# Gate pieces spread over nine chunks, the last two weight pieces in plain float32, the layer norm twelve pieces later

## The chip, the cores and the metric

The kernel runs on the eight cores of one Trainium2 chip. Each core runs the same program on its own share of the frames, and no core talks to another. The metric is the device time of the slowest core, in microseconds (us).

## What is computed

One encoder layer for two request groups that share one set of weights, a prompt of 512 frames and a stream of 64 new frames over 1024 cached ones. Everything is float32.

```python
mod = silu(c) @ w_ada + b_ada                    # 2048 x 6144
shift, scale, gate = split(mod, 3)
h = rmsnorm(x, norm_g) * (1 + scale) + shift
q, k, v, f_logit, g_a, glu_in, g_b, m_a, m_b = split(h @ w_in)
attn = forgetting_attention(rmsnorm(q), rmsnorm(k), v, log_sigmoid(f_logit + b_f))   # 8 heads of 128
y_a = attn * silu(g_a)
u = ga_lin * sigmoid(ga_gate)                    # the two halves of glu_in
cv = depthwise_causal_conv31(u) + conv_b
y_b = silu(layernorm(cv, ln_g, ln_b)) * silu(g_b)
merged = sigmoid(m_a) * (y_a @ w_oa) + sigmoid(m_b) * (y_b @ w_ob)
x = x + gate * (merged @ w_out)
```

## The kernel before

Each core owns up to 74 frames and keeps a window of 512. Nearly all its time goes by one list, STREAM, of 338 weight pieces. A piece is 128 rows of 1024 float32 numbers (512 KB; the 16 "kv0" pieces are a little smaller). SyncE (SP in the rows) loads the pieces in the order of the list into a ring of 12 slots, w_raw, and loads a piece into a slot only when the piece 12 earlier has been used.

To multiply float32 numbers in three fast passes, a piece is split: ScalarE (ACT) copies it to w_hi, rounded to the type fp32r (line 719), VectorE (DVE) takes w_raw minus w_hi into w_lo, in the slot of the raw piece (line 929), and TensorE (PE) multiplies hi by hi, hi by lo and lo by hi. Two kinds of piece are not split: "ada" pieces (the shift and scale part of w_ada), which TensorE takes as they are, and the 32 "gate" pieces (the gate part of w_ada), which VectorE multiplies by silu(c) and adds up in gate_acc (line 942); TensorE does nothing with those.

The list: 64 ada pieces with the 16 kv0 pieces among them; chunk q 0; then nine chunks of eight pieces (ga 0, gl 0, gg 0, q 1, ga 1, gl 1, gg 1, gb 0, gb 1), each mixed with two "kv" pieces of 24 matmuls and some gate pieces; then the merge chunks ma 0, mb 0, ma 1, mb 1 and so on to mb 3; then the pieces of w_oa and w_ob ("pa", "pb"), and 32 pieces of w_out ("out"). A chunk piece, a pa, pb or out piece is six matmuls of 512 columns. The function mixed(kv, own, n) puts n gate pieces into a chunk.

Smaller steps hang on the list by number. make_plan writes them with at(engine, n, step): engine runs the step after piece n (TensorE) or before it prepares the next piece (the others). begins and follows find such an n from an estimate of TensorE's time. VectorE and ScalarE prepare piece n + 4 at step n in the merge chunks and later, up to 7 split pieces ahead before. Each engine runs its steps and pieces in program order, so that a step that waits holds up the pieces behind it. The steps that matter here:

- the convolution: GpSimd (POOL) multiplies by the taps and adds (lines 689 and 695), 31 of each for each half of the channels; the second half starts after chunk gg 1 (step conv_in 1 on VectorE).
- the layer norm's chain: channel_tiles 0 (VectorE, line 1169, waits for the convolution), channel_sum 0 (TensorE, line 1355), centre (VectorE), ln_square (ScalarE), channel_tiles 1, channel_sum 1, ln_root and ln_silu (ScalarE), ln_scale and conv_branch (VectorE), conv_high and conv_low, which give yb_hi and yb_lo for the pb pieces.
- merge, turn_merged, merged_high, merged_low: the merged rows, turned and split, the left side of w_out's matmuls.
- residual j (VectorE, lines 1214 and 1217): multiplies a finished 512 columns by the gate and adds x.

Of the kernel before, what the change touches and what calls it, by code (L numbers as in the profile page):

```python
# [27 lines left out]
ACT = mybir.ActivationFunctionType  # L28
# [3 lines left out]
P = 128  # L32
# [63 lines left out]
def make_plan():  # L96
# [30 lines left out]

    stream += chunk("q", 0)
    later_keys = HEADS0 + 1
    for own, (h, v), n in ((("ga", 0), (3, 1), 4), (("gl", 0), (4, 0), 4), (("gg", 0), (4, 1), 4),  # L130
                           (("q", 1), (5, 0), 4), (("ga", 1), (5, 1), 4), (("gl", 1), (6, 0), 4),
                           (("gg", 1), (6, 1), 4), (("gb", 0), (7, 0), 4), (("gb", 1), (7, 1), 0)):
        stream += mixed(key_value(h, v), chunk(*own), n)
    stream += [u for c in range(KT // HC) for name in ("ma", "mb") for u in chunk(name, c)]
    stream += [(name, j, r) for j in range(KT // HC) for name in ("pa", "pb") for r in range(H // CK)]
# [142 lines left out]
    pe(n, 0.5, "turn_attended")  # L278
    at("act", n + 1, "attended_high")
    at("dve", begins(1, n), "attended_low")  # L280
    n = where["chunk", "ma", 1, 5]
    at("dve", n, "channel_tiles", 0)
    n = follows(4, n)
    pe(n, 0.2, "channel_sum", 0)
# [32 lines left out]
STREAM, PLAN = make_plan()  # L317
STEPS = len(STREAM) + 2
RAW_ONLY = ("ada", "gate")
SPLIT = {}  # L320
for _n, _u in enumerate(STREAM):
    if _u[0] not in RAW_ONLY:
        SPLIT[_n] = len(SPLIT)
WHERE = {u: n for n, u in enumerate(STREAM)}
KV0_PIECES = [n for n, u in enumerate(STREAM) if u[0] == "kv0"]
FIRST = KV0_PIECES[-1] + 1
# [19 lines left out]

def multiplied(n):

    return SPLIT[n] + 1


def chunk_done(name, c):
# [3 lines left out]
def build(nc, a, o):  # L356
    ctx = ExitStack()
    with ctx:
# [10 lines left out]
        def sb(name, shape, dt=F32):  # L369
            n = 4  # L370
            for s in shape[1:]:
                n *= s
            return place(name, shape, room(n), dt)
# [116 lines left out]
        def sem(name):  # L490
# [213 lines left out]
        def _(act):  # L704
# [65 lines left out]
            def stage(what, *arg):  # L770
# [132 lines left out]
                if what == "merged_high":  # L903
                    j, = arg
                    act.wait_ge(mg_turned, j + 1)
                    act.activation(mg_hi[:, HC * j:HC * (j + 1)].rearrange("p j q -> p (j q)"), ps[:, B_SC + j % 2, 0:HC * OWN], ACT.Copy).then_inc(mg_hi_ready, 1)

            for n in range(FIRST, STEPS):
                for s in PLAN["act"].get(n, []):
# [319 lines left out]
        def _(pe):  # L1229
# [218 lines left out]

            def piece(n):
                kind, *arg = STREAM[n]  # L1450
                pe.wait_ge(lo_ready, SPLIT[n] + 1)
                if kind == "kv":

                    h, v, r = arg
                    if r == 0 and (h, v) == (HEADS0, 1):
                        pe.wait_ge(k0_kept, HEADS0)
                    elif r == 0:
                        pe.wait_ge(kv_kept, 2 * (h - HEADS0) + v)
                    for kk in range(KV_K):
                        k = KV_K * r + kk  # L1460
                        for m, (w, x) in enumerate(keys_first(n)):
                            mm = pe.matmul(ps[:, B_KV], w[:, P * kk:P * (kk + 1)], x[:, k], start=(k == 0 and m == 0), stop=(k == KT - 1 and m == 2))  # L1462
                if kind == "chunk":

                    name, c, q = arg
                    first = EXT0 if name in ("gl", "gg") else OWN0
                    if q == 0:
                        i = CHUNKS.index((name, c))
                        last = [p for p in range(i) if chunk_bank(*CHUNKS[p]) == chunk_bank(name, c)]
                        if not last:  # L1470

                            pe.wait_ge(*((k0_kept, 1), (v0_kept, 1), (kv_kept, 2 * (H - HEADS0)))[chunk_bank(name, c)])
                        elif last[-1] < GATED:

                            pe.wait_ge(chunk_read, last[-1] + (2 if CHUNKS[last[-1]][0] == "gl" else 1))
                        else:
                            pe.wait_ge(m_ready, last[-1] - GATED + 1)
                    for kk in range(CK):
                        k = CK * q + kk
                        for m, (x, w) in enumerate(frames_first(n, (h_hi, h_lo))):  # L1480
                            mm = pe.matmul(ps[0:WIN - first, chunk_bank(name, c)], x[:, k, first:WIN], w[:, CW * kk:CW * (kk + 1)],  # L1481
                                           start=(k == 0 and m == 0), stop=(k == KT - 1 and m == 2))
                if kind in ("pa", "pb"):

                    j, r = arg
                    b = kind == "pb"
                    if r == 0:
                        if j == 0:
                            pe.wait_ge(m_ready, 2 * KT // HC - 2 + b)
                            pe.wait_ge(yb_lo_ready if b else ya_lo_ready, 1)  # L1490
                        if j == 1:
                            pe.wait_ge(m_ready, 2 * KT // HC)
                        if j >= 2:
                            pe.wait_ge(m_evac, 2 * (j - 1))
                    for kk in range(CK):
                        k = CK * r + kk
                        for m, (x, w) in enumerate(frames_first(n, (yb_hi, yb_lo) if b else (ya_hi, ya_lo))):
                            mm = pe.matmul(ps[0:OWN, 2 * (j % 2) + b], x[:, k], w[:, CW * kk:CW * (kk + 1)],  # L1498
                                           start=(k == 0 and m == 0), stop=(k == H - 1 and m == 2))
                if kind == "out":  # L1500
                    j, q = arg
                    if j < 2:
                        pe.wait_ge(mg_lo_ready, CK * q // HC + 1)
                    if q == 0 and j < 2:
                        pe.wait_ge(gate_ready, KT // HC)
                    if q == 0 and j >= 2:
                        pe.wait_ge(y_mult, j - 1)
                    for kk in range(CK):
                        k = CK * q + kk
                        for m, (x, w) in enumerate(frames_first(n, (mg_hi, mg_lo))):  # L1510
                            mm = pe.matmul(ps[0:OWN, B_F + j % 2], x[:, k], w[:, CW * kk:CW * (kk + 1)],  # L1511
                                           start=(k == 0 and m == 0), stop=(k == KT - 1 and m == 2))
                mm.then_inc(w_used, 1)

            for n in range(FIRST, STEPS):
                if n in SPLIT:
                    piece(n)
                for s in PLAN["pe"].get(n, []):
                    stage(*s)
# [119 lines left out]
```

## Time and profile before

| | us |
|---|---|
| median of 3 runs | 638.08 (637.81 to 664.14) |
| the profiled execution | 639.1 |
| its span, slowest core (core 1) | 637.4 |
| outside the span | 1.7 |
| spans of the other cores | 630.1 to 637.1 |
| TensorE busy, slowest core | 593.2 (93%) |
| DMA queue q1, share of 16 engines | 95.1% |

A row of engine time is busy time. Matmuls are pipelined, so the row of one matmul (390 ns) is longer than the step from one to the next, and a window in which TensorE is always busy says only that it never ran dry.

### The profile page before, as it was taken

The numbers are of one execution on the slowest core, as the hardware profiler recorded it, in microseconds if no ns is written. First come the engines' busy times: TensorE is split into PE (matmuls) and PEld (weight loads), VectorE is DVE, ScalarE is ACT, GpSimd is POOL, SyncE is SP. The second block draws the span as 40 slices with busy tenths as digits, with TensorE's granted clock in tenths as the row PEclk, the third lists the DMA queues.
The fourth block names the chain that finished last, engine by engine and source line by source line (L and its number), as shares of the span: only waits on it lengthen the run. The fifth ranks groups of instructions, "written<-read, shape, count | busy, mean of one in ns | idle before, by whom it ended". The sixth has DMA issues, their size and how long they took to land.

```text
span 637.4 us, 8524 instructions; the slowest of 8 cores (630.1 to 637.4 us)
## 1 busy us (share of the span) xinstructions
PE 593.2 (93%) x3146; PEld 398.9 (63%) x3146; DVE 473.8 (74%) x498; ACT 369.2 (58%) x467; POOL 184.5 (29%) x147
## 2 busy tenths in 40 slices
PE   6469899999999999999999999999989999899986
PEld 4137666668576777776777777765555565556553
DVE  3523333347688777789999987977977887999786
ACT  5423333337666746474755637667658976676663
POOL 2000000000000000099999909999920002000000
PEclk9769999999999999999999999999989999799999
DMA  8999999999999999999999999979979999999991
GB/s 240 315 339 318 323 321 333 321 323 333 324 291 303 274 325 290 330 279 324 274 309 302 313 301 302 296 244 273 323 231 314 339 339 310 326 345 314 342 317 63
DMA packets 56937, 192.53 MB, mean 302 GB/s; under 512 B 9966, under 2 KB 10350, under 8 KB 56383
## 3 DMA queue, kind: packets, MB, share of 16 engines
q1 hardware_dynamic: 56896, 191.99, 95.1%
q8 instruction: 25, 0.41, 0.3%
q14 instruction: 16, 0.13, 0.1%
HBM read 190.62 MB, written 1.34 MB: 301 GB/s over the span
## 4 chain that ended last, share of the span: by engine, by line
PE 52%; DMA 24%; POOL 13%; DVE 5%; ACT 3%; SPq 2%; issue 1%; POOLq 0%; ACTq 0%; DVEq 0%
DMA w_raw<-in_w 20%; PE ps L1481 19%; PE ps L1462 11%; POOL acc L695 7%; POOL taps L689 6%; PE ps L1498 5%; PE ps L1292 5%; DVE w_lo L929 2%; DMA x_t<-in_x 2%; PE ps L1511 2%; PE ps L1399 2%; PE ps L1418 2%; PE ps L1263 2%; ACT w_hi L719 2%; DMA past_k<-in_past_k 1%
## 5 line engine op out<-in xcount | busy, mean ns | idle before, releaser
L929 DVE TENSOR_TENSOR w_lo<-w_raw,w_hi 128x1024 fp32r<-128x1024 f32 (+1 forms) x242 | 320.7, 1354 | 72.5 <-ACT w_hi L719 71.8
L719 ACT ACTIVATE w_hi<-w_raw 128x1024 fp32r<-128x1024 f32 (+1 forms) x242 | 248.1, 1048 | 131.2 <-DMA w_raw<-in_w 86.9
L689 POOL TENSOR_TENSOR taps<-ext,conv_w 128x296 f32<-128x296 f32 x62 | 80.4, 1298 | 285.0 <-DVE ext L1100 280.5
L1481 PE MATMUL ps<-w_hi,h_hi 128*74 128x512 f32 (+1 forms) x288 | 116.3, 404 | 2.6 <-DVE w_lo L929 2.5
L1481 PE MATMUL ps<-w_lo,h_hi 128*74 128x512 f32 (+1 forms) x288 | 113.6, 394 | 0.0
L1481 PE MATMUL ps<-w_hi,h_lo 128*74 128x512 f32 (+1 forms) x288 | 113.3, 393 | 0.0
L695 POOL TENSOR_TENSOR acc<-taps,acc 128x296 f32<-128x296 f32 x58 | 93.7, 1616 | 0.0
L1481 PEld LDWEIGHTS ps<-w_hi,h_hi 128*74 128x74 f32 (+1 forms) x288 | 43.1, 150 | 29.1 <-DVE w_lo L929 8.5
L1481 PEld LDWEIGHTS ps<-w_lo,h_hi 128*74 128x74 f32 (+1 forms) x288 | 43.0, 149 | 23.8 <-issue 0.5
L1462 PE MATMUL ps<-h_hi,w_hi 128*128 128x512 f32 x144 | 56.6, 393 | 0.0
L1462 PE MATMUL ps<-h_hi,w_lo 128*128 128x512 f32 x144 | 56.2, 390 | 0.0
L1462 PE MATMUL ps<-h_lo,w_hi 128*128 128x512 f32 x144 | 56.0, 389 | 0.0
L1481 PEld LDWEIGHTS ps<-w_hi,h_lo 128*74 128x74 f32 (+1 forms) x288 | 43.2, 150 | 20.0 <-issue 0.4
L1292 PE MATMUL ps<-h_hi,w_hi 128*128 128x512 f32 x112 | 46.0, 411 | 0.0
L942 DVE SCALAR_TENSOR_TENSOR gate_acc<-w_raw,c_silu,gate_acc 128x1024 f32<-128x1024 f32 x30 | 45.1, 1503 | 0.0
L1263 PE MATMUL ps<-w_raw,c_pad 128*32 128x256 f32 x512 | 37.7, 423 | 8.0 <-DMA w_raw<-in_w 7.9
L1292 PE MATMUL ps<-h_hi,w_lo 128*128 128x512 f32 x112 | 43.9, 392 | 0.0
L1292 PE MATMUL ps<-h_lo,w_hi 128*128 128x512 f32 x112 | 43.7, 390 | 0.0
L757 ACT ACTIVATE x_t<-x_t,shift_s,scale_c 128x448 f32<-128x448 f32 x16 | 12.1, 754 | 44.8 <-DVE scale_c L993 44.8
L971 DVE TENSOR_TENSOR h_lo<-x_t,h_hi 128x512 fp32r<-128x512 f32 x16 | 11.0, 688 | 35.1 <-PE ps L1302 32.7
L1263 PEld LDWEIGHTS ps<-w_raw,c_pad 128*32 128x32 f32 x512 | 15.6, 118 | 28.8 <-DMA w_raw<-in_w 16.4
L1462 PEld LDWEIGHTS ps<-h_hi,w_hi 128*128 128x128 f32 x144 | 27.0, 188 | 5.9
(193 smaller groups left out, 749.0 us busy)
## 6 DMA issues: line engine op xcount, KB each, us to landing
w_raw<-in_w SPq DMA_DIRECT2D x322, 512.0 KB, 9.1
w_raw<-in_w_kv SPq DMA_DIRECT2D x16, 448.0 KB, 10.9
past_v<-in_past_v SPq DMA_DIRECT2D x8, 576.0 KB, 6.6
x_t<-in_x SPq DMA_DIRECT2D x4, 1024.0 KB, 11.0
past_k<-in_past_k SPq DMA_DIRECT2D x8, 512.0 KB, 8.3
x_own<-in_x_own SPq DMA_DIRECT2D x4, 128.0 KB
out_y<-y_out SPq DMA_DIRECT2D x4, 128.0 KB
ext<-in_state SPq DMA_DIRECT2D x1, 416.0 KB, 11.4
```

What stands on the lines that cost most here:

```text
L689: pool.tensor_tensor(taps[:, w % 2], ext[:, four, w:w + OWN], conv_w[:, four, w:w + 1].broadcast_to([P, HC, OWN]), ALU.mult).then_inc(conv ...
L695: pool.tensor_tensor(acc[:] if w < W else cv[:, four], taps[:, (w - 1) % 2], acc[:] if w > 1 else conv_w[:, four, W:W + 1].broadcast_to([P ...
L719: act.activation(w_hi[:, s % PARTS, 0:w], w_raw[:, n % RING, 0:w], ACT.Copy).then_inc(hi_ready, 1)
L929: dve.tensor_tensor(w_lo[:, n % RING, 0:w], w_raw[:, n % RING, 0:w], w_hi[:, s % PARTS, 0:w].bitcast(F32), ALU.subtract).then_inc(lo_ready, 1)
L942: ins = dve.scalar_tensor_tensor(out=dst, in0=w_raw[:, n % RING], scalar=c_silu[:, k:k + 1], in1=dst, op0=ALU.mult, op1=ALU.add)
L1263: mm = pe.matmul(ps[TC * j:TC * (j + 1), B_SS, 0:2 * P], c_pad[:, CK * q + kk], w_raw[:, n % RING, 2 * P * j:2 * P * (j + 1)], start=(q == ...
L1292: mm = pe.matmul(ps[:, j], w[:, P * j:P * (j + 1)], x[:, k], start=(k == 0 and m == 0), stop=(k == KT - 1 and m == 2))
L1399: mm = pe.matmul(ps[0:OWN, b, 0:n], qn[:, t], past_k[:, at - WIN:at - WIN + n] if at else kn[:], start=False, stop=True)
L1418: mm = pe.matmul(ps[0:OWN, B_AV, 0:P], p_t[0:n, j], v_tok[:, j] if j < ST else past_v[0:n, j - ST], start=(j == 0), stop=(j == KEY_T - 1))
L1462: mm = pe.matmul(ps[:, B_KV], w[:, P * kk:P * (kk + 1)], x[:, k], start=(k == 0 and m == 0), stop=(k == KT - 1 and m == 2))
L1481: mm = pe.matmul(ps[0:WIN - first, chunk_bank(name, c)], x[:, k, first:WIN], w[:, CW * kk:CW * (kk + 1)], start=(k == 0 and m == 0), stop= ...
L1498: mm = pe.matmul(ps[0:OWN, 2 * (j % 2) + b], x[:, k], w[:, CW * kk:CW * (kk + 1)], start=(k == 0 and m == 0), stop=(k == H - 1 and m == 2))
```

## The change

Three edits.

1. The number of gate pieces in the nine chunks was 4, 4, 4, 4, 4, 4, 4, 4, 0 and is 2, 3, 4, 4, 4, 4, 4, 4, 3. There are 32 both times. Inside the nine chunks the other pieces move up by as many places as gate pieces left from ahead of them (two or three); from piece 209 on the list is as it was.
2. The layer norm's chain starts at piece ma 2, 1 (number 243) and not at ma 1, 5 (number 231), twelve pieces later; its other steps follow by the same estimates. The step conv_low moves from piece 254 to 267. The pieces pb that need it begin at 278.
3. The last two pieces of w_out (numbers 336 and 337) are not split. TensorE multiplies them as they landed, in plain float32, by mg_f, a float32 copy of the last 512 merged channels. ScalarE makes mg_f right after merged_high 3, and waits for merged_low 3 first.

```diff
-    for own, (h, v), n in ((("ga", 0), (3, 1), 4), (("gl", 0), (4, 0), 4), (("gg", 0), (4, 1), 4),
+    for own, (h, v), n in ((("ga", 0), (3, 1), 2), (("gl", 0), (4, 0), 3), (("gg", 0), (4, 1), 4),
                            (("q", 1), (5, 0), 4), (("ga", 1), (5, 1), 4), (("gl", 1), (6, 0), 4),
-                           (("gg", 1), (6, 1), 4), (("gb", 0), (7, 0), 4), (("gb", 1), (7, 1), 0)):
+                           (("gg", 1), (6, 1), 4), (("gb", 0), (7, 0), 4), (("gb", 1), (7, 1), 3)):
...
-    n = where["chunk", "ma", 1, 5]
+    n = where["chunk", "ma", 2, 1]
     at("dve", n, "channel_tiles", 0)
...
+UNSPLIT = (len(STREAM) - 2, len(STREAM) - 1)
+USED, SPLIT = {}, {}
 for _n, _u in enumerate(STREAM):
     if _u[0] not in RAW_ONLY:
-        SPLIT[_n] = len(SPLIT)
+        USED[_n] = len(USED)
+        if _n not in UNSPLIT:
+            SPLIT[_n] = len(SPLIT)
...
+        mg_f = sb("mg_f", [P, HC, OWN])
...
                     act.activation(mg_hi[:, HC * j:HC * (j + 1)].rearrange("p j q -> p (j q)"), ps[:, B_SC + j % 2, 0:HC * OWN], ACT.Copy).then_inc(mg_hi_ready, 1)
+                    if j == KT // HC - 1:
+                        act.wait_ge(mg_lo_ready, j + 1)
+                        act.activation(mg_f[:].rearrange("p j q -> p (j q)"), ps[:, B_SC + j % 2, 0:HC * OWN], ACT.Copy).then_inc(mg_f_ready, 1)
...
-                pe.wait_ge(lo_ready, SPLIT[n] + 1)
+                if n in SPLIT:
+                    pe.wait_ge(lo_ready, SPLIT[n] + 1)
+                else:
+                    pe.wait_ge(*slot_landed(n))
+                    pe.wait_ge(mg_f_ready, 1)
...
+                        else:
+                            mm = pe.matmul(ps[0:OWN, B_F + j % 2], mg_f[:, k - KT + HC], w_raw[:, n % RING, CW * kk:CW * (kk + 1)],
+                                           start=False, stop=(k == KT - 1))
```

Where the instructions stand. First VectorE around the start of the layer norm, before: ch_sum is channel_tiles, ya_lo the low part of the attention's result, cv the convolved channels.

```order
L1159 SCALAR_TENSOR_TENSOR y_a<-ps,stat_inv,y_a 74x128
L929 TENSOR_TENSOR w_lo<-w_raw,w_hi 128x1024
L1169 TENSOR_REDUCE ch_sum<-cv 128x74
L929 TENSOR_TENSOR w_lo<-w_raw,w_hi 128x1024 x3
L1162 TENSOR_TENSOR ya_lo<-ps,ya_hi 128x592
L1172 TENSOR_SCALAR mu<-ps 128x74
L1174 TENSOR_TENSOR cv<-cv,mu 128x592
L929 TENSOR_TENSOR w_lo<-w_raw,w_hi 128x1024 x5
```

And the same place on VectorE in the changed kernel (its lines are numbered 8 higher here):

```order
L1167 SCALAR_TENSOR_TENSOR y_a<-ps,stat_inv,y_a 74x128
L937 TENSOR_TENSOR w_lo<-w_raw,w_hi 128x1024 x4
L1170 TENSOR_TENSOR ya_lo<-ps,ya_hi 128x592
L937 TENSOR_TENSOR w_lo<-w_raw,w_hi 128x1024 x10
L1177 TENSOR_REDUCE ch_sum<-cv 128x74
L937 TENSOR_TENSOR w_lo<-w_raw,w_hi 128x1024 x4
L1180 TENSOR_SCALAR mu<-ps 128x74
L1182 TENSOR_TENSOR cv<-cv,mu 128x592
```

One piece was prepared between the last attention row and ch_sum, and now fourteen are. Next ScalarE at the second half of the chain, before: rs_c is ln_root, cv is ln_silu, m_sig a sigmoid of a merge chunk.

```order
L710 ACT_TABLE_LOAD
L888 ACTIVATE rs_c<-ps,eps_c 128x74
L890 ACTIVATE rs_c<-rs_c 128x74
L719 ACTIVATE w_hi<-w_raw 128x1024 x4
L710 ACT_TABLE_LOAD
L895 ACTIVATE cv<-cv,ln_gb 128x74 x8
L719 ACTIVATE w_hi<-w_raw 128x1024 x3
L710 ACT_TABLE_LOAD
L824 ACTIVATE m_sig<-ps 74x512
```

And ScalarE in the changed kernel:

```order
L715 ACT_TABLE_LOAD
L893 ACTIVATE rs_c<-ps,eps_c 128x74
L895 ACTIVATE rs_c<-rs_c 128x74
L724 ACTIVATE w_hi<-w_raw 128x1024 x2
L715 ACT_TABLE_LOAD
L829 ACTIVATE m_sig<-ps 74x512
L724 ACTIVATE w_hi<-w_raw 128x1024 x2
L715 ACT_TABLE_LOAD
L900 ACTIVATE cv<-cv,ln_gb 128x74 x8
L724 ACTIVATE w_hi<-w_raw 128x1024 x6
L715 ACT_TABLE_LOAD
L829 ACTIVATE m_sig<-ps 74x512
```

A sigmoid now falls between ln_root and ln_silu, so that there are four table loads in the place of three. Last VectorE at the end of the program, before:

```order
L929 TENSOR_TENSOR w_lo<-w_raw,w_hi 128x1024 x8
L1214 TENSOR_TENSOR y_gated<-ps,gate_row 74x512
L1217 TENSOR_TENSOR y_out<-y_gated,x_own 74x512
L929 TENSOR_TENSOR w_lo<-w_raw,w_hi 128x1024 x4
L1214 TENSOR_TENSOR y_gated<-ps,gate_row 74x512
L1217 TENSOR_TENSOR y_out<-y_gated,x_own 74x512
```

And VectorE at the end of the changed kernel:

```order
L937 TENSOR_TENSOR w_lo<-w_raw,w_hi 128x1024 x8
L1222 TENSOR_TENSOR y_gated<-ps,gate_row 74x512
L1225 TENSOR_TENSOR y_out<-y_gated,x_own 74x512
L937 TENSOR_TENSOR w_lo<-w_raw,w_hi 128x1024 x2
L1222 TENSOR_TENSOR y_gated<-ps,gate_row 74x512
L1225 TENSOR_TENSOR y_out<-y_gated,x_own 74x512
```

Two splits are left behind residual 2, where four stood.

## Rows read from the trace of the kernel before

**Rows 1.** The page, part 2: the span in 40 slices of 15.9 us.

```profile
POOL 2000000000000000099999909999920002000000
DMA  8999999999999999999999999979979999999991
GB/s 240 315 339 318 323 321 333 321 323 333 324 291 303 274 325 290 330 279 324 274 309 302 313 301 302 296 244 273 323 231 314 339 339 310 326 345 314 342 317 63
```

**Rows 2.** Windows of 20 us: early in the mixed chunks, and at their end.

```profile
180.00:200.00 20.00, 20.00 (x103) 14.65 (x101) 17.16 (x22) 13.55 (x19) 0.00 (x0) 1.00 0.99 294
400.00:420.00 20.00, 20.00 (x92) 14.26 (x91) 18.22 (x14) 14.20 (x17) 19.45 (x14) 1.00 0.92 292
420.00:440.00 20.00, 20.00 (x94) 12.89 (x93) 15.81 (x13) 9.55 (x12) 19.37 (x17) 1.00 0.85 227
```

**Rows 3.** Timeline from 461 us: start, duration, engine, line, operation, [idle before].

```profile
461.63 1.45 DVE L929 TENSOR_TENSOR w_lo<-w_raw,w_hi 128x1024 fp32r<-128x1024 f32 x1
...
464.24 0.39 PE L1481 MATMUL ps<-w_lo,h_hi 128*74 128x512 f32 x1
...
466.29 1.18 DVE L1169 TENSOR_REDUCE ch_sum<-cv 128x74 f32<-128x592 f32 x1 [3.21 <-POOL cv L695]
...
467.52 0.55 PE L1355 MATMUL ps<-ch_sum,ones 128*128 128x74 f32 x2 [2.89 <-DVE ch_sum L1169]
...
467.81 0.69 PE L1481 MATMUL ps<-w_hi,h_hi 128*74 128x512 f32 x1
...
471.22 0.39 PE L1481 MATMUL ps<-w_lo,h_hi 128*74 128x512 f32 x1
```

**Rows 4.** Windows of 5 us around it: length, busy PE, PEld, DVE, ACT, POOL, PEclk, DMA share, GB/s.

```profile
465.00:470.00 5.00, 2.48 (x7) 1.58 (x8) 3.71 (x4) 2.25 (x3) 1.11 (x2) 0.77 0.66 224
470.00:475.00 5.00, 5.00 (x21) 3.17 (x20) 4.97 (x7) 2.46 (x3) 0.00 (x0) 0.89 0.53 126
...
480.00:485.00 5.00, 5.00 (x24) 3.22 (x23) 3.94 (x5) 4.45 (x7) 0.00 (x0) 1.00 0.92 299
```

**Rows 5.** Groups by form on DVE: w_lo in 440 to 462 us and 467 to 485 us; gates in 383 to 400.

```profile
L929 DVE TENSOR_TENSOR w_lo<-w_raw,w_hi 128x1024 fp32r<-128x1024 f32 x13 | 21.5, 1713 | 2.8 <-ACT w_hi L719 2.8
...
L929 DVE TENSOR_TENSOR w_lo<-w_raw,w_hi 128x1024 fp32r<-128x1024 f32 x13 | 15.1, 1217 | 1.1 <-ACT w_hi L719 1.1
...
L942 DVE SCALAR_TENSOR_TENSOR gate_acc<-w_raw,c_silu,gate_acc 128x1024 f32<-128x1024 f32 x2 | 3.7, 1842 | 0.0
```

**Rows 6.** Waits in 410 to 456 us: total, times, longest.

```profile
DVE w_lo L929 <- ACT w_hi L719: 6.5, 3, 2.8
```

**Rows 7.** Timeline of ACT from 480 us.

```profile
480.49 0.59 ACT L824 ACTIVATE m_sig<-ps 74x512 f32<-74x512 f32 x1 [1.56 <-PE ps L1481]
...
483.87 3.89 ACT L719 ACTIVATE w_hi<-w_raw 128x1024 fp32r<-128x1024 f32 x4
487.77 1.28 ACT L710 ACT_TABLE_LOAD   x1
489.07 2.83 ACT L895 ACTIVATE cv<-cv,ln_gb 128x74 f32<-128x74 f32 x8
```

**Rows 8.** The chain that ended last, core 1, at its end: start, duration, what.

```profile
623.57 0.06 DVE w_lo L929
...
624.71 0.69 DVE y_gated L1214
...
626.11 1.15 DVE w_lo L929
...
627.30 5.77 PE ps L1511 x24
```

**Rows 9.** The same chain at 554 us: one float32 matmul of 512 columns (recorded as two).

```profile
554.14 0.86 PE ps L1437 x2
```

**Rows 10.** Timeline of ACT and DVE from 592 us.

```profile
594.26 0.46 DVE L1204 TENSOR_TENSOR mg_lo<-ps,mg_hi 128x296 fp32r<-128x296 f32 x1
...
597.21 1.06 ACT L719 ACTIVATE w_hi<-w_raw 128x1024 fp32r<-128x1024 f32 x1 [1.21 <-DMA w_raw<-in_w]
```

More of the change, by code:

```diff
@@ L319 @@
 RAW_ONLY = ("ada", "gate")
-SPLIT = {}
+UNSPLIT = (len(STREAM) - 2, len(STREAM) - 1)
+USED, SPLIT = {}, {}
 for _n, _u in enumerate(STREAM):
     if _u[0] not in RAW_ONLY:
-        SPLIT[_n] = len(SPLIT)
+        USED[_n] = len(USED)
+        if _n not in UNSPLIT:
+            SPLIT[_n] = len(SPLIT)
 WHERE = {u: n for n, u in enumerate(STREAM)}
@@ L347, in multiplied @@
 def multiplied(n):
-    return SPLIT[n] + 1
+    return USED[n] + 1
 def chunk_done(name, c):
@@ L531, in build @@
         yb_hi_ready, yb_lo_ready = sem("yb_hi_ready"), sem("yb_lo_ready")
+        mg_f_ready = sem("mg_f_ready")
         m_evac, mg_ready, mg_turned, mg_hi_ready, mg_lo_ready, y_mult, y_ready = (
@@ L1509, in piece @@
                         k = CK * q + kk
-                        for m, (x, w) in enumerate(frames_first(n, (mg_hi, mg_lo))):
-                            mm = pe.matmul(ps[0:OWN, B_F + j % 2], x[:, k], w[:, CW * kk:CW * (kk + 1)],
-                                           start=(k == 0 and m == 0), stop=(k == KT - 1 and m == 2))
+                        if n in SPLIT:
+                            for m, (x, w) in enumerate(frames_first(n, (mg_hi, mg_lo))):
+                                mm = pe.matmul(ps[0:OWN, B_F + j % 2], x[:, k], w[:, CW * kk:CW * (kk + 1)],
+                                               start=(k == 0 and m == 0), stop=(k == KT - 1 and m == 2))
+                        else:
+                            mm = pe.matmul(ps[0:OWN, B_F + j % 2], mg_f[:, k - KT + HC], w_raw[:, n % RING, CW * kk:CW * (kk + 1)],
+                                           start=False, stop=(k == KT - 1))
                 mm.then_inc(w_used, 1)
             for n in range(FIRST, STEPS):
-                if n in SPLIT:
+                if n in USED:
                     piece(n)
```

## The prediction

> **What bounds the kernel now.** I read the page's 40 slices first [rows 1]. The DMA row stands at 9 nearly throughout; only two slices fall to 7, those from 414 us and from 462 us. The POOL row, which is the convolution, ends in the second. So the first question is what the transfers wait for. Two stretches answer differently.
>
> In the mixed chunks TensorE is the bound. From 180 to 200 us and again from 400 to 440 us it is busy 20.00 of 20 us, while the DMA share is 0.99, then 0.92 and 0.85 [rows 2]: the ring is full and the next load waits until TensorE frees a slot. One piece takes 512 KB at 327 GB/s, the mean of the nine slices from the 31st on [rows 1], 1.60 us of transfer. A chunk piece takes TensorE 6 x 0.24 = 1.44 us (24 matmuls in 5.77 us [rows 8]), a kv piece four times that and a gate piece nothing. In the merge chunks there are only chunk pieces, so TensorE asks for one every 1.44 us and gets one every 1.60 us, and from there to the end every microsecond in which the DMA engines idle is lost.
>
> It is lost once, at 463 to 485 us. The timeline shows it [rows 3]: VectorE ends a w_lo at 461.63 + 1.45 = 463.08 us, then sits in channel_tiles 0 for 3.21 us until GpSimd has finished the convolution. TensorE has run its pieces by 464.24 + 0.24 us and stands at channel_sum 0 for 2.89 us, although the next piece is ready. When it goes on, eight matmuls take from 467.81 to 471.22 us, 0.43 us each and not 0.24: the granted clock fell to its lower level, 1.2 GHz, after that idle time (0.77 in the mean of the window [rows 4]). No slot is freed meanwhile, and the DMA share drops to 0.66, 0.53 and, two windows on, 0.92 [rows 4].
>
> **The layer norm's chain, twelve pieces later.** Removed: the wait. GpSimd's end does not move, since the convolution starts off a step of TensorE that is bound by TensorE, and gate pieces are no work of TensorE. VectorE reaches channel_tiles 0 at the earliest 12 x 1.44 = 17 us after 463 us, at 480 us; the convolution ends at 466.3 us. The slack is 14 us, so the wait goes completely.
>
> What is it worth? By the transfers: 5 x (0.34 + 0.47 + 0.08) = 4.45 us of DMA idle time [rows 4]. By TensorE: it would have gone on at 464.5 us and been at its ninth matmul by 466.4 us, where it was at 471.2 us; the 0.3 us of channel_sum it still has to do: 4.5 us. VectorE must keep it fed: until 466.3 us it makes a w_lo in 1.71 us beside GpSimd, after that in 1.22 us [rows 5]. With one piece ready at 463.1 us, the next are ready at 464.8 and 466.5 us, and TensorE wants them at 465.9 and 467.4 us: no new gap. The two prices agree; the end is tied to the transfers, so I take **4.5 us**. The bounds: 3.2 us (VectorE's own wait, if the clock's loss comes back elsewhere) and 5.0 us, if the smaller dips around it go too.
>
> Added there: nothing on VectorE or TensorE, whose steps are the same ones later. ScalarE gets a fourth table load between ln_root and the sigmoid behind conv_high, 1.28 us [rows 7]. The stretch holds then 4 x 1.28 us of loads, 2.83 us of ln_silu, and four small steps (ln_root, two sigmoids, conv_high) at about the 0.59 us of a sigmoid, 10.3 us in all, and ten w_hi at 0.97 us [rows 7]: 20.0 us, against 16.0 us in which ten pieces land. ScalarE ends 4.0 us late. What hides it: w_lo is made four pieces ahead of TensorE (5.8 us), slots of the ring hold more than landing pieces, and a late TensorE costs the transfers nothing as long as some of the 12 slots are still open to them. If that cover is gone it costs up to 4.0 us (a rival, below). I take 0.
>
> The table load itself is a point where rule and row part. The row has 1.28 us for the load and the next ACTIVATE right behind it (487.77 + 1.28, then 489.07 us) [rows 7]. The Trainium skill, page "ScalarE: Activation LUTs", section "What ACT_TABLE_LOAD costs", gives some 2.66 us for every switch, load and drain. By that page the added switch is 2.7 us and not 1.3 us, and the four loads together 5.5 us longer than I have them, which by itself would more than double ScalarE's lateness. This trace does not show the second half, and the sum keeps to the row.
>
> **The gate pieces.** Three leave the first two chunks and go to the last. Early, TensorE never ran dry [rows 2], and a piece that isn't there saves it nothing: gain 0, at most the few tenths of small gaps. Late, three more pieces take 3 x 1.60 = 4.8 us of transfer. The idle DMA time of 400 to 440 us is 20 x (0.08 + 0.15) = 4.6 us [rows 2], made of just this: the ring was full. By piece 210 both kernels have loaded the same pieces up to slot 222, so that the backlog with which the merge chunks begin is the same within 0.2 us. VectorE gets 3 x 1.84 = 5.5 us of multiplies beside GpSimd [rows 5], and waits there 6.5 us for ScalarE, which is itself ahead [rows 6]. SyncE issues the same loads, only in another order; the stores and the past_k and past_v loads stay at the same neighbours. Sum 0. Without that cover it costs the 5.5 us.
>
> **The last two pieces in float32.** Removed: two w_hi and two w_lo. They are on no path: the chain's end [rows 8] goes w_lo of piece 333 (623.57 us), residual 2 (624.71 us, 1.4 us), w_lo of 334 (ends 627.26 us), and then 24 matmuls of TensorE without a break, 5.77 us. The splits of 336 and 337 run beside that. Added: the two pieces cost 4 float32 matmuls of 0.86 us [rows 9], 3.44 us, instead of 12 x 0.24 = 2.88 us: **0.6 us longer**, all of it on the path. Were instead the last landing the bound, the edit would save 1.06 + 1.22 us and cost 0.3 us. The Trainium skill, page "FP8 and Floating Point Precision", section "TensorE Precision Notes", has true float32 as four passes. By four passes at this case's 0.24 us the two pieces take 3.84 us, 1.0 us longer and not 0.6; the row is of the same shape and decides.
>
> mg_f makes ScalarE wait for mg_lo, which came at 594.26 + 0.46 us, and copy for 0.4 us; some 1.8 us of w_hi are pushed back. But two pieces later ScalarE waits 1.21 us for a landing anyhow [rows 10]: 0.
>
> **Sum.** 639.1 - 4.5 + 0.6 = 635.2 us for a profiled execution. That one stood 1.0 us above the median of before, so the median is 638.08 - 3.9 = **634.2 us**. A measurement of this kernel tells about 2% (13 us) from no change, and this is well inside.
>
> **Rivals.**
> - Only part of the 4.5 us reaches the end, 635.8 to 638 us: the merges make VectorE nearly the bound late on (w_lo 1.22 us [rows 5], and four merge steps for every eight pieces). For it: TensorE's small waits for w_lo at the end. Against: all shift together. 0.20.
> - Slower than before: ScalarE's burst is paid in full. It decides where TensorE's lateness at piece 266 isn't made up (0.16 us a piece) over the 70 pieces to the end, 634.2 + 4.0 = 638.2 us, and with one more fall of the clock after a wait like that of rows 3 (8 x 0.2 us) 639.8 us. For: before, the chain ran with more pieces landed ahead. Against: 70 x 0.16 us is 11 us. The 2.66 us a switch of the Trainium skill, page "ScalarE: Activation LUTs", would make it likelier. The row speaks against that. 0.12.
> - Last landing bounds the tail, so that the float32 pieces help by 2.0 us: 638.08 - 4.5 - 2.0 = 631.6 us. Against: residual 2 stands between on this core [rows 8]. 0.09.
> - The gate pieces miss their cover on VectorE, +5.5 us: 639.7 us. 0.05.
> - The wait isn't removed but changes place (channel_sum 0 or the pb pieces wait now): 638.08 + 0.6 = 638.7 us. yb_lo stands at piece 267, 11 pieces ahead of its use, 17 us. 0.04.
> - The forecast, 632.5 to 635.8 us: 0.50.
>
> **How the numbers follow.** The range takes the forecast, the partial gain and the tail case, and the lower part of the slower ones: 631.5 to 638.4 us, leaving some 0.2 outside. Faster by over 2% would need 625.3 us, which no case gives: 0.01. Slower by over 2%, 650.8 us: 0.01. Within: 0.98.
>
> **What would show it.** Right: no wait of ch_sum for cv; DMA share 0.95 or more in every 5 us window from 440 to 610 us; granted clock 1.00 at 465 to 475 us; w_lo of the last DMA pieces some 4.5 us earlier; four float32 matmuls of 3.4 us at the end; DMA share in 420 to 440 us up to some 0.95. Wrong: TensorE waits of several us for w_lo between 495 and 530 us, a DMA share below 0.9 there, or waits at 420 to 440 us behind gate_acc.

## The result, and the profile after

| | before | changed |
|---|---|---|
| median, us | 638.08 | 634.89 (633.21 to 636.94, 7 runs) |
| ratio, 95% interval | 1 | 0.9948 (0.9931 to 0.9965) |
| ratio measured once more, beside other kernels on one chip | 1 | 0.9927 (0.9902 to 0.9951) |
| profiled execution, us | 639.1 | 636.4 |
| span of the slowest core, us | 637.4 (core 1) | 634.7 (core 2) |

The changed kernel is 3.3 us faster by the first measurement (2.2 to 4.4 us) and 4.7 us by the second (3.1 to 6.3 us), each worked out as the ratio's distance from 1 times 638 us. The forecast of 3.9 us lies in both. The kernel before has medians of 635.7, 638.1 and 643.4 us on different chips, 1.2% apart, so that below only ratios to it on the same chip are compared. Some executions, like the 664.14 us of the first table, are in a slower state of the chip, and the ratios leave them out.

First the page of the changed kernel, core 2, the two rows that matter of [rows 1].

```profile
POOL 2000000000000000079999906999993000300000
DMA  8999999999998799999999999999999999999992
```

The two sevens of the DMA row at 414 and 462 us are gone. A new dip stands at 190 to 222 us, where gate pieces were taken out. And the POOL row goes on a slice longer than before: on this core the convolution ends in the slice from 476 us.

The windows answer to [rows 2] and [rows 4]; the columns are those of [rows 4].

```profile
420.00:440.00 20.00, 19.63 (x91) 13.04 (x90) 19.35 (x15) 14.16 (x16) 19.45 (x15) 1.00 0.99 302
...
440.00:445.00 5.00, 5.00 (x24) 3.15 (x23) 3.87 (x5) 4.97 (x7) 4.92 (x4) 1.00 0.86 270
...
450.00:455.00 5.00, 5.00 (x23) 3.08 (x22) 5.00 (x5) 4.07 (x6) 4.92 (x4) 1.00 0.91 318
...
465.00:470.00 5.00, 5.00 (x24) 3.14 (x23) 5.00 (x4) 4.80 (x6) 4.92 (x3) 1.00 1.00 356
470.00:475.00 5.00, 4.85 (x21) 2.65 (x20) 5.00 (x5) 4.13 (x6) 4.84 (x4) 1.00 1.03 314
...
510.00:515.00 5.00, 1.98 (x9) 1.04 (x8) 1.65 (x2) 5.00 (x10) 0.00 (x0) 0.89 1.00 330
515.00:520.00 5.00, 5.00 (x13) 2.89 (x12) 5.00 (x6) 4.33 (x5) 0.00 (x0) 0.50 1.00 352
```

Where the DMA share was 0.66 and 0.53 it is 1.00 and 1.03, and the granted clock stays at 1.00. VectorE, the third busy number, is now occupied 19.35 of 20 us at 420 to 440, and 15.81 before [rows 2]. New is the stretch from 510 us: TensorE is busy only 1.98 of 5 us, and in the next window the granted clock is 0.50, the lower of its two levels, with 13 matmuls where 24 fit. The DMA share beside it is 1.00 both times. This is the longest such wait of the eight cores, the others have 2.2 to 2.5 us. The waits between 495 and 545 us name the cause:

```profile
DVE w_lo L937 <- ACT w_hi L724: 6.6, 4, 3.7
...
PE ps L1493 <- DVE w_lo L937: 3.0, 1, 3.0
```

ScalarE's own timeline there (start, duration) shows what keeps it from w_hi, three of the four table loads among it (the fourth is at 518 us).

```profile
500.61 1.28 ACT L715 ACT_TABLE_LOAD   x1
...
504.45 1.28 ACT L715 ACT_TABLE_LOAD   x1
505.74 0.59 ACT L829 ACTIVATE m_sig<-ps 74x512 f32<-74x512 f32 x1
506.24 1.99 ACT L724 ACTIVATE w_hi<-w_raw 128x1024 fp32r<-128x1024 f32 x2
508.25 1.28 ACT L715 ACT_TABLE_LOAD   x1
509.54 2.83 ACT L900 ACTIVATE cv<-cv,ln_gb 128x74 f32<-128x74 f32 x8
```

Between 508.25 and 512.27 us it makes no w_hi, VectorE then waits 3.7 us and TensorE 3.0 us.

Now the convolution and its reader, first before (core 1), then changed (core 2). A row has the shortest, median and longest duration in ns and then the first and last start; the last start is that of the second half of the channels, whose first operation is the acc from conv_w and whose last one is cv.

```profile
L695 POOL TENSOR_TENSOR acc<-taps,conv_w x2: 684/684/685, 271.1 to 383.3; 128x296 f32<-128x296 f32 x2
L695 POOL TENSOR_TENSOR cv<-taps,acc x2: 808/1217/1626, 364.4 to 465.4; 128x296 f32<-128x296 f32 x2
```

```profile
L700 POOL TENSOR_TENSOR acc<-taps,conv_w x2: 682/684/685, 274.4 to 387.7; 128x296 f32<-128x296 f32 x2
L700 POOL TENSOR_TENSOR cv<-taps,acc x2: 1618/1620/1622, 364.2 to 480.6; 128x296 f32<-128x296 f32 x2
```

```profile
L1177 DVE TENSOR_REDUCE ch_sum<-cv x1: 1262/1262/1262, 485.4 to 485.4; 128x74 f32<-128x592 f32 x1
```

The second half now runs from 387.7 to 480.6 + 1.6 = 482.2 us, 94.5 us. Before, on core 1, it ran from 383.3 to 465.4 + 0.8 = 466.2 us, 82.9 us, and 82.9 to 83.1 us on the other cores. In the changed kernel VectorE comes to channel_tiles 0 at 485.4 us without a wait. On core 0 the end is at 476.6 and the start of channel_tiles 0 at 479.9 us. The wait of [rows 3] is gone on all cores, but there are 3.2 to 5.6 us of room left on the eight cores, not 14.

Last the chain that ended last, which answers to [rows 8].

```profile
617.90 1.07 ACT w_hi L724
...
621.36 0.69 DVE y_gated L1222
622.76 1.14 DVE w_lo L937
623.94 3.02 PE ps L1524 x12
626.96 3.45 PE ps L1527 x8
```

It goes through the same steps, residual 2 ahead of the w_lo of piece 334, but it begins one piece earlier: the w_hi of 617.90 us is that of piece 332. Like with like is piece 333. Its w_hi on the slowest core, before and now:

```profile
622.47 1.06 ACT L719 ACTIVATE w_hi<-w_raw 128x1024 fp32r<-128x1024 f32 x1 [0.95 <-DMA w_raw<-in_w]
```

```profile
619.12 1.06 ACT L724 ACTIVATE w_hi<-w_raw 128x1024 fp32r<-128x1024 f32 x1 [0.16 <-DMA w_raw<-in_w]
```

That is 3.3 us earlier; as the mean of the eight cores of the two executions it is 5.2 us. At the end TensorE takes 3.02 + 3.45 = 6.47 us where it took 5.77, 0.7 us more, which leaves 2.7 us between the two spans.

### The profile page after: what moved, and what is told of

The parts are those of the page before. It is cut to its first block, busy times and chain, and to the rows that moved or that the text cites. A ratio compares the mean times of both kernels' runs of the same rounds, so it can differ in the third digit from the quotient of the medians.

```text
span 634.7 us, 8514 instructions; the slowest of 8 cores (627.2 to 634.7 us)
## 1 busy us (share of the span) xinstructions
PE 593.4 (94%) x3142; PEld 399.6 (63%) x3142; DVE 471.4 (74%) x496; ACT 366.7 (58%) x467; POOL 193.1 (30%) x147
## 4 chain that ended last, share of the span: by engine, by line
PE 54%; DMA 21%; DVE 12%; SPq 5%; ACT 4%; issue 3%; ACTq 0%; DVEq 0%
DMA w_raw<-in_w 20%; PE ps L1493 19%; PE ps L1474 13%; DVE w_lo L937 10%; PE ps L1510 4%; PE ps L1524 4%; PE ps L1300 4%; PE ps L1426 2%; PE ps L1407 2%; SPq L577 2%; ACT w_hi L724 2%; SPq L628 2%; PE ps L1271 2%; DMA past_k<-in_past_k 2%; ACT L715 1%
## 5 line engine op out<-in xcount | busy, mean ns | idle before, releaser
L724 ACT ACTIVATE w_hi<-w_raw 128x1024 fp32r<-128x1024 f32 (+1 forms) x240 | 243.9, 1046 | 126.2 <-DMA w_raw<-in_w 86.4
L694 POOL TENSOR_TENSOR taps<-ext,conv_w 128x296 f32<-128x296 f32 x62 | 83.9, 1355 | 292.9 <-DVE ext L1108 288.4
L1493 PE MATMUL ps<-w_hi,h_lo 128*74 128x512 f32 (+1 forms) x288 | 114.6, 398 | 0.0
L700 POOL TENSOR_TENSOR acc<-taps,acc 128x296 f32<-128x296 f32 x58 | 97.4, 1679 | 0.0
L1271 PEld LDWEIGHTS ps<-w_raw,c_pad 128*32 128x32 f32 x512 | 15.9, 120 | 28.3 <-DMA w_raw<-in_w 15.6
```

Source lines behind the costliest of these rows:

```text
L694: pool.tensor_tensor(taps[:, w % 2], ext[:, four, w:w + OWN], conv_w[:, four, w:w + 1].broadcast_to([P, HC, OWN]), ALU.mult).then_inc(conv ...
L700: pool.tensor_tensor(acc[:] if w < W else cv[:, four], taps[:, (w - 1) % 2], acc[:] if w > 1 else conv_w[:, four, W:W + 1].broadcast_to([P ...
L724: act.activation(w_hi[:, s % PARTS, 0:w], w_raw[:, n % RING, 0:w], ACT.Copy).then_inc(hi_ready, 1)
L1271: mm = pe.matmul(ps[TC * j:TC * (j + 1), B_SS, 0:2 * P], c_pad[:, CK * q + kk], w_raw[:, n % RING, 2 * P * j:2 * P * (j + 1)], start=(q == ...
```

## How GpSimd and VectorE slow each other

The late end of the convolution has a cause that the kernel before shows as well. First its VectorE, then its GpSimd, from the timeline of core 1.

```profile
426.14 1.85 DVE L929 TENSOR_TENSOR w_lo<-w_raw,w_hi 128x1024 fp32r<-128x1024 f32 x1
430.14 3.44 DVE L929 TENSOR_TENSOR w_lo<-w_raw,w_hi 128x1024 fp32r<-128x1024 f32 x2 [2.15 <-ACT w_hi L719]
```

```profile
426.99 1.55 POOL L689 TENSOR_TENSOR taps<-ext,conv_w 128x296 f32<-128x296 f32 x1
428.50 0.82 POOL L695 TENSOR_TENSOR acc<-taps,acc 128x296 f32<-128x296 f32 x1
429.40 0.69 POOL L689 TENSOR_TENSOR taps<-ext,conv_w 128x296 f32<-128x296 f32 x1
430.05 0.83 POOL L695 TENSOR_TENSOR acc<-taps,acc 128x296 f32<-128x296 f32 x1
430.96 1.55 POOL L689 TENSOR_TENSOR taps<-ext,conv_w 128x296 f32<-128x296 f32 x1
```

While VectorE is idle (427.99 to 430.14 us) a taps takes 0.69 and an acc 0.82 us; beside a w_lo the taps takes 1.55 us, and an acc 1.8 (below). In the changed kernel VectorE has no idle time from 450 us to the end of the convolution, and both engines fall into step (core 2):

```profile
450.83 11.84 DVE L937 TENSOR_TENSOR w_lo<-w_raw,w_hi 128x1024 fp32r<-128x1024 f32 x7
```

```profile
451.35 1.81 POOL L700 TENSOR_TENSOR acc<-taps,acc 128x296 f32<-128x296 f32 x1
453.24 1.55 POOL L694 TENSOR_TENSOR taps<-ext,conv_w 128x296 f32<-128x296 f32 x1
454.75 1.81 POOL L700 TENSOR_TENSOR acc<-taps,acc 128x296 f32<-128x296 f32 x1
```

Two w_lo's take 2 x 1.69 = 3.4 us, and one taps with one acc takes 454.75 - 451.35 = 3.4 us. Alone they would be 2 x 1.22 = 2.4 [rows 5] and 1.5 us, 3.9 us one behind the other. So they run nearly in turns: more work of this kind on VectorE takes GpSimd's time as well.

The Trainium skill, page "SBUF — State Buffer", section "Who interferes with whom", says that a VectorE instruction with two inputs in SBUF contends with a GpSimd instruction that reads SBUF. The Trainium skill, page "SBUF — State Buffer", section "Summary: rules for kernel authors", says of such a pair that the second one to issue fully blocks until the first finishes. The trace agrees that they take turns: 3.4 us for the four, and 2.4 us would do if they ran side by side. Strictly one behind the other they would need 3.9 us, so that the measured time is a little under full blocking.

## The experiments

Twelve more runs were made, the last of them the changed kernel again. All ratios are to the kernel before.

**The chain alone.** All pieces split, the gate pieces where they were.

```diff
-    n = where["chunk", "ma", 1, 5]
+    n = where["chunk", "ma", 2, 1]
```

> The kernel before with one edit: the layer norm's chain starts at piece 243 and not at 231. The prediction's theory: VectorE's wait for the convolution (3.2 us) and TensorE's wait behind it (2.9 us) go, the convolution ends where it did (466 to 470 us on the cores), and the time falls by 4.5 us, to 633.6 us (ratio 0.993). Rival 1, only part of it reaches the end: 634.6 to 637 us. Rival 2, ScalarE's crowded stretch at 500 to 520 us is paid: 638 us or more, with a DMA share under 0.95 there. A third one, from the changed kernel's trace, where the convolution ended at 475 to 482 us: if VectorE's freedom from the wait is what slows GpSimd, it ends some 5 us later here too; if the gate pieces do it, it ends at 466 to 471 us.

Measured: 0.9939 (0.9916 to 0.9962), 3.9 us less (2.4 to 5.4). This holds the 4.5 us of the prediction and also a part of them. No wait for cv on any core. The convolution and ch_sum on core 0:

```profile
L695 POOL TENSOR_TENSOR acc<-taps,conv_w x2: 682/684/685, 275.5 to 387.7; 128x296 f32<-128x296 f32 x2
L695 POOL TENSOR_TENSOR cv<-taps,acc x2: 1632/1633/1634, 369.1 to 472.0; 128x296 f32<-128x296 f32 x2
```

```profile
L1169 DVE TENSOR_REDUCE ch_sum<-cv x1: 1232/1232/1232, 483.7 to 483.7; 128x74 f32<-128x592 f32 x1
```

The second half takes from 387.7 to 473.6 us, 85.9 us and not 82.9 (85.6 to 85.9 us on the eight cores). What differs beside it is that VectorE no longer stands still for 3.2 us at its end. The room before ch_sum is 10 us.

**The gate pieces alone.**

```diff
-    ... (("ga", 0), (3, 1), 4), (("gl", 0), (4, 0), 4), ... (("gb", 1), (7, 1), 0)
+    ... (("ga", 0), (3, 1), 2), (("gl", 0), (4, 0), 3), ... (("gb", 1), (7, 1), 3)
```

> The kernel before with one edit: the gate pieces are 2, 3, six fours and 3. The prediction's theory (nothing, since VectorE has idle time for three more multiplies and GpSimd's end does not move): 638.1 us, ratio 1.000, VectorE's wait for the convolution stays at 3.2 us. The rival, from the changed kernel's trace: the three multiplies fill the idle time in which GpSimd ran fast (0.69 and 0.83 us an operation there, 1.55 and 1.80 us beside a busy VectorE), the convolution ends 5 to 9 us later, and since channel_tiles 0 is where it was, VectorE waits 6 to 9 us for it and not 3.2: 641 to 644 us, ratio 1.005 to 1.009.

Measured: 1.0057 (1.0035 to 1.0079), 3.6 us more. The rival was right. The waits of core 7 at 455 to 485 us, and its windows:

```profile
DVE ch_sum L1169 <- POOL cv L695: 6.3, 1, 6.3
PE ps L1355 <- DVE ch_sum L1169: 5.9, 1, 5.9
```

```profile
470.00:475.00 5.00, 0.00 (x0) 0.00 (x0) 0.92 (x1) 1.89 (x3) 3.75 (x6) 0.96 0.79 301
475.00:480.00 5.00, 4.70 (x12) 2.96 (x13) 4.97 (x7) 0.00 (x0) 0.00 (x0) 0.50 0.02 3
480.00:485.00 5.00, 5.00 (x20) 3.04 (x19) 5.00 (x6) 4.68 (x6) 0.00 (x0) 0.86 0.59 196
```

The second half of the convolution takes 85.7 us on this core (388.3 to 474.0) and 85.7 to 86.1 on the eight. VectorE waits 6.3 to 7.8 us on the eight cores and waited 3.2. For five microseconds the DMA engines move nothing (share 0.02): in these three windows they are idle for 5 x (0.21 + 0.98 + 0.41) = 8.0 us where it was 4.45. A second thing is new: TensorE waits once for VectorE between 406 and 436 us, for the rows that it turns (tile nat), 0.3 to 1.9 us on the eight cores, and in the kernel before it never does.

**The multiplies taken out again.** Is it the multiplies or the loads? The gate pieces as in the run above, but of the last three VectorE multiplies 8 columns.

```diff
+                cut = 8 if i >= len(GATES) - 3 else UW
+                dst = gate_acc[:, UW * half:UW * half + cut]
```

> The kernel with the gate pieces alone moved (2, 3, six fours and 3), but of the last three gate pieces VectorE multiplies 8 columns of 1024; the pieces are loaded as before, and the rest of their product is left out. If VectorE's multiplies slowed the convolution, its end goes back to 466 to 470 us, VectorE's wait to some 3.2 us, and the time to 638 us, ratio 1.000. If the three loads or the other order did it, nothing changes: wait 6 to 8 us, ratio 1.006.

Measured: 1.0004 (0.9987 to 1.0021). On core 1 the second half runs from 382.8 to 465.8 us, 83.0 us, as before. So it is VectorE's three multiplies that cost the 3.6 us. They could do so through the convolution or through TensorE's wait for nat, which is also gone on six of the eight cores here. The runs below, with the chain moved, decide for the convolution: there the multiplies cost nothing, although the wait for nat is in them. VectorE's wait for cv is not back at 3.2 us:

```profile
DVE ch_sum L1170 <- POOL cv L695: 5.4, 1, 5.4
```

VectorE comes earlier, at 460.4 us, since it multiplies less; the convolution is as long as before, and so is the kernel. What goes with the kernel's time is the end of the convolution, not the length of the wait for it.

**The float32 pieces alone** (the third part of the change, the others undone).

> The kernel before with one edit: the last two pieces are not split and multiplied in plain float32. The prediction's theory: the path at the end goes through residual 2 and w_lo of piece 334, four float32 matmuls take 3.44 us in place of 2.88: 638.7 us, ratio 1.001. The rival, that the last landing bounds the tail: 636.1 us, ratio 0.997.

Measured: 1.0022 (1.0004 to 1.0039), 1.4 us more. The sign is the prediction's, and its 0.6 us lies in the interval (0.3 to 2.5 us); the rival's 0.997 doesn't. Its slowest core, 7, ends so:

```profile
612.19 21.17 PE ps L1524 x84
633.35 3.45 PE ps L1527 x8
```

TensorE runs without a break over the last 88 matmuls; a longer matmul then costs its full length. The path of the prediction, through residual 2, is not that of this core, and before it was that of six of the eight cores; on both paths the last matmuls stand at the end.

**The chain and the gate pieces, all pieces split** (the changed kernel without its third part).

> The changed kernel without its third part: the chain twelve pieces later and the gate pieces 2, 3, six fours and 3, but all pieces split. The prediction's theory: 0.6 us faster than the changed kernel, that is 634.3 us, ratio 0.994, and the same time as with the chain alone. Rival, the float32 pieces do help (the last landing bounds): 636 to 637 us. Second rival, the later gate pieces cost something even with the chain moved, because VectorE has no idle time left from 440 to 480 us: this run is then 1 us or more above the run with the chain alone.

Measured: 0.9935 (0.9910 to 0.9960), 4.1 us less. The same as the chain alone (0.9939): with the chain out of the way the moved gate pieces neither cost nor bring anything that shows.

**Residual 2 later**, with all pieces split, and in the changed kernel.

```diff
+        late = 2 if j == 2 else 1
-        at("dve", where["out", j, PIECES - 1] + 1, "residual", j)
+        at("dve", where["out", j, PIECES - 1] + late, "residual", j)
```

> The chain twelve pieces later and the gate pieces moved, all pieces split, and residual 2 behind the last w_lo instead of ahead of the w_lo of piece 334. If the path at the end goes through residual 2 (1.4 us), this takes 1.3 us off: ratio 0.9915 where the run without the move had 0.9935. The rival: on most cores TensorE runs without a break over the end anyway, or the last landing stands right behind: 0.9935.

> The changed kernel, all three parts, with residual 2 behind the last w_lo. By the path through residual 2: 1.3 us less than the changed kernel, ratio 0.993. The float32 pieces still cost their 0.6 us against the run with all pieces split. The rival: once residual 2 is out of the way the last landing bounds the end, and the float32 pieces then win 1 to 2 us: this run is the fastest, ratio 0.990.

Measured: 0.9943 (0.9926 to 0.9960) and 0.9947 (0.9926 to 0.9967); nothing gained. The edit did less than its expectation says. The timeline of VectorE in the first of the two (core 6):

```profile
615.72 1.23 DVE L930 TENSOR_TENSOR w_lo<-w_raw,w_hi 128x1024 fp32r<-128x1024 f32 x1 [0.46 <-ACT w_hi L720]
616.87 0.68 DVE L1215 TENSOR_TENSOR y_gated<-ps,gate_row 74x512 f32<-74x512 f32 x1
...
618.19 3.49 DVE L930 TENSOR_TENSOR w_lo<-w_raw,w_hi 128x1024 fp32r<-128x1024 f32 x3
```

Residual 2 stands one w_lo further on, behind that of piece 334 and ahead of three others. TensorE has 1.44 us of work while VectorE needs 1.4 + 1.15 us for the residual and the next w_lo, so 1.1 of the 1.4 us stay on the path, as they did one piece earlier. No run has residual 2 behind all of them, so that what it costs stays open. The two runs also set float32 against split: 0.0004 apart, 0.3 us, which doesn't tell 0.6 from nothing.

**The chain sixteen pieces later.** Start at piece 247, gate pieces moved, all pieces split.

> The chain sixteen pieces later and not twelve (from piece 247), gate pieces moved, all pieces split. Then no sigmoid falls between ln_root and ln_silu: three table loads in that stretch and not four. If TensorE's wait of 2 to 3 us for w_lo at 510 us is hidden, as the DMA share of 1.00 says, nothing changes: ratio 0.9935. The rival: the wait and the fall of the clock behind it do reach the end, and this is up to 2 us faster: 0.990.

Measured: 0.9931 (0.9908 to 0.9954), as with twelve. The waits of TensorE at 500 to 530 us (core 6):

```profile
PE ps L1481 <- DVE w_lo L929: 1.7, 2, 0.9
```

With three table loads the longest wait is 0.8 to 0.9 us on the eight cores, where the changed kernel has 2.2 to 3.0, and the clock stays at 1.00 on all of them. No time is gained that the measurement shows.

**More work on ScalarE.**

```diff
+                    for i in range(16):
+                        half = slice(37 * (i % 2), 37 * (i % 2) + 37)
+                        act.activation(taps[:, i // 8, i // 2 % HC, half], ident[:, half], ACT.Copy)
```

> The changed kernel with 16 more small copies on ScalarE ahead of ln_silu, some 0.3 us each, 4 to 5 us in all, in the stretch at 508 us in which TensorE already waits 3 us for a w_lo. If a late TensorE costs nothing there as long as the ring has open slots, the time is that of the changed kernel, ratio 0.9948, though TensorE then waits 7 to 8 us. The rival that the prediction priced at up to 4.0 us: the lateness is paid from here on, ratio 1.001, and the DMA share falls under 0.95 between 510 and 530 us.

Measured: 0.9955 (0.9936 to 0.9974). A small copy took 0.13 us and not 0.3, so that 2.1 us were added:

```profile
505.43 2.09 ACT L901 ACTIVATE taps<-ident 128x37 f32<-128x37 f32 x16
```

```profile
515.00:520.00 5.00, 5.00 (x21) 3.10 (x20) 4.41 (x5) 4.97 (x6) 0.00 (x0) 0.90 0.86 236
```

TensorE's wait is 4.4 us, and now the DMA share shows a dip, 0.86 on core 2 and 0.80 on core 6, which the changed kernel, with a wait of 3.0 us, did not have. Over 490 to 530 us the eight cores have a mean share of 0.97: 1.1 us of idle time. That fits the 1.8 us between this run and the changed kernel on the same chip (0.9927), though the intervals overlap. The DMA shares say that the cover was nearly used up; the times alone don't show it.

**The chain eight pieces later, gate pieces moved, all pieces split** (start at piece 239).

> Gate pieces moved, all pieces split, and the layer norm's chain eight pieces later than before and not twelve (from piece 239). In the changed kernel the convolution ended at 475 to 482 us and channel_tiles 0 began at 479 to 485. Four pieces of 1.6 us earlier it stands at 473 to 479 us: VectorE waits 0 to 3 us for the convolution. If the twelve pieces are needed once the gates are moved, the wait is back, and with it 1 to 2 us: ratio 0.9955. If the prediction's 14 us of slack held, there is no wait and the ratio is 0.9935.

Measured: 0.9951 (0.9932 to 0.9969). Five of eight cores wait for the convolution again, each for the same time:

```profile
DVE ch_sum L1169 <- POOL cv L695: 1.7, 1, 1.7
```

**A version put together, and the changed kernel again.**

> A version put together from what the runs pointed to: the gate pieces where they were (eight fours), the chain sixteen pieces later, all pieces split, residual 2 behind the last w_lo. No part of it should cost anything: ratio 0.992 to 0.993. If the moved gate pieces do help once the chain is out of the way, it is 0.995 instead.

> The changed kernel once more, beside the three others on one chip: ratio 0.9948 as before, 1 to 1.5 us above the version of the run before this one, of which 0.6 us are the float32 pieces.

Measured: 0.9927 (0.9904 to 0.9949) and 0.9927 (0.9902 to 0.9951). As above, residual 2 is one w_lo later in the first and not behind the last. No version beats the changed kernel by what can be measured.

The DMA idle time ties the runs together. It is 30 x (1 - share) in the window 460 to 490 us, as the mean of the eight cores; the row of the slowest core before is this one, of which the others are like:

```profile
460.00:490.00 30.00, 27.11 (x120) 17.05 (x119) 25.70 (x25) 19.79 (x25) 5.95 (x6) 0.94 0.84 266
```

| kernel | idle DMA, us | against before, us | time against before, us |
|---|---|---|---|
| before | 4.7 | | |
| gate pieces alone | 7.7 | +3.0 | +3.6 |
| gate pieces, multiplies cut | 5.8 | +1.1 | +0.3 |
| float32 alone | 4.0 | -0.7 | +1.4 |
| chain alone | 0.4 | -4.3 | -3.9 |
| changed | 0.0 | -4.7 | -3.3 |
| changed, again | 0.1 | -4.6 | -4.7 |
| changed, ScalarE busy | 0.2, and 1.1 later | -3.4 | -2.9 |
| changed, residual 2 one w_lo later | -0.1 | -4.8 | -3.4 |
| the same, all pieces split | -0.1 | -4.8 | -3.6 |
| chain 8 later, gates moved | 1.4 | -3.3 | -3.1 |
| chain 16 later, gates moved | 0.0 | -4.7 | -4.4 |
| chain 16 later, gates old, residual 2 one w_lo later | 0.9 | -3.8 | -4.7 |

A share can be read slightly above 1.00, so that an idle time can come out below zero. Each time has an interval of 1.1 to 1.6 us on either side. The kernels with float32 pieces take 0.7 us more at the end, which this window doesn't hold. With it all rows agree within the interval but two, by 0.1 and 0.3 us: the split one with residual 2 later, and float32 alone. Float32 alone is also a measure of the spread, for it is the kernel before up to piece 335, and has 4.0 us and not 4.7.

The idle time of the mixed chunks does not count in the same way. The moved gate pieces take it from 5.1 to 1.1 us at 400 to 440 us, and from 1.5 to 5.2 us at 160 to 240 us: it is only moved to where the pieces were taken out.

## Why the prediction came out, step by step

- **What bounds.** Held. The end is tied to the transfers, and what moving the chain and the gate pieces gives or costs goes with the DMA time that is idle at 460 to 490 us (the table above).
- **The chain, 4.5 us.** Held: 3.9 us alone (2.4 to 5.4), by the removed wait, and in the changed kernel the clock is at 1.00 and the DMA share at 1.00 and 1.03 in 465 to 475 us. The kernels without the wait and with all pieces split are 3.6 to 4.7 us faster, so that 4.5 us is not told from a somewhat smaller gain. The prediction asked for a share of 0.95 in every window from 440 us on; on core 2, 440 to 445 and 450 to 455 us have 0.86 and 0.91, 1.2 us in all. As the mean of the eight cores the idle time from 440 to 460 us is 0.1 us, in both kernels.
- **"GpSimd's end does not move", and the slack of 14 us.** This step failed. The start didn't move (the second half began at 381 to 388 us in both kernels), but the half took 92.0 to 94.5 us where it took 83, and ended at 475 to 482 us where it ended at 465 to 470. The prediction had the numbers for it: it took a w_lo as 1.71 us beside GpSimd and 1.22 without [rows 5], and did not ask what the same meeting does to GpSimd. Two things slow it: VectorE no longer stands idle at the end, waiting for it (chain alone: 85.6 to 85.9 us), and three more multiplies fill VectorE's gaps (alone: 85.7 to 86.1 us). The two together give more than their sum, because with the gates alone VectorE's long wait lets GpSimd catch up. An estimate from the rows above: in a wait of 6.3 us GpSimd does 6.3 / 1.5 pairs of a taps and an acc, which beside VectorE take 3.4 us each, 14.3 us; without the wait the 85.7 us become 93.7 us. The slack was 3.2 to 5.6 us, enough by little: with eight pieces and not twelve the wait is back on five cores.
- **The gate pieces, 0.** The number held in the changed kernel only, since the chain had moved away (chain alone and chain with gates, 0.9939 and 0.9935). By themselves they cost 3.6 us. The prediction's rival for them, VectorE not keeping up with TensorE at 420 to 440 us, is there in small: TensorE waits 0.3 to 1.6 us for nat between 404 and 434 us in the changed kernel, and not before. That costs nothing that shows. The cost comes at 470 us, through GpSimd. The parts don't add: -3.9 and +3.6 alone, -4.1 together.
- **ScalarE's crowded stretch, hidden.** Held as to the time, by a thinner cover than 0.16 us in each of 70 pieces suggests. But TensorE waited 2.2 to 3.0 us for a w_lo, which the prediction had listed as a sign of being wrong, and on the slowest core its clock fell to 0.50 in the next window. So of the covers that the prediction names, the w_lo's made four pieces ahead (5.8 us) did not suffice, and the ring did. The wait was a poor sign, because a late TensorE costs only when the ring has no open slot, and the DMA share of 1.00 said that it had. 2.1 us more on ScalarE took 1.1 us of DMA time. The three table loads shown took 1.28 us each with the next ACTIVATE right behind (504.45 + 1.28, then 505.74 us), as the prediction had read in [rows 7]. The prediction cites 2.66 us for a whole switch from the Trainium skill, page "ScalarE: Activation LUTs", section "What ACT_TABLE_LOAD costs". The trace agrees with its load of some 1.28 us, and the drain that makes up the rest does not appear.
- **Float32, +0.6 us.** Held: the row has 0.7 us, the run alone 1.4 (0.3 to 2.5). The four matmuls took 3.45 us, 0.86 us each. The landing was not the bound: on core 2 of the changed kernel the DMA share is 0.00 from 625 to 630 us, and the first float32 matmul begins at 626.96. Beside the other parts of the change the 0.6 us are too small to show.
- **The sum.** -3.9 us was forecast and -3.3 and -4.7 were measured. It came out although the slack was mis-sized by 8 to 11 us, because the slack stayed above zero. That the margin was large enough was luck: the prediction's reason for it was the step that failed, and four pieces less bring a part of the wait back.

Open is what residual 2 costs when it stands behind all w_lo's, and where the spread between the cores of one run comes from (627.2 to 634.7 us in the changed kernel), since the slowest core sets the time.

## What to carry to other kernels

Where one engine's wait has been cover for another, ask whose time its idle time was. An instruction of VectorE that fits a gap is not free while GpSimd works beside it, and the price is paid by whoever waits for GpSimd. Before moving work, write down the slack of the next join and how each part of the change spends it, and measure the parts apart: here one part cost 3.6 us alone and nothing beside another. And judge a stall by the resource that bounds: 3 us of an idle TensorE and a fall of its clock cost nothing that shows while the DMA share stood at 1.00, and with 4.4 us the share fell and 1.1 us of DMA time went.

## What the runs showed of the hardware

- GpSimd's TENSOR_TENSOR of 128x296 float32 took 0.69 us (multiply) and 0.82 us (add) with VectorE idle, and 1.55 and 1.81 us beside a VectorE TENSOR_TENSOR with both inputs in SBUF, which itself went from 1.22 to 1.7 us.
- After 5 us in which TensorE did nothing, the next window of 5 us had a granted clock of 0.50 and 12 matmuls; after a wait of 3.0 us it was 0.50 and 13 matmuls, and after waits of at most 0.9 us it stayed at 1.00. Between them it went both ways: in the second profile of the changed kernel it stayed at 1.00 on six cores after waits of 1.9 to 2.5 us, and stood at 0.66 and 0.67 in one window on the two others, beside waits of 2.3 and 2.4 us.
- A ScalarE copy of 128x37 took 0.13 us in a row of sixteen, and a silu of 128x74 0.35 us in a row of eight.
